# Expert with the most tokens: 128 tokens as three products of rounded parts over the whole array, and a weight ring of eleven units

**Profiler page.** How to read it: one execution, slowest core, us unless ns; L and a number is a source line. 1 busy time by engine, 2 the same in 40 slices (tenths; PEclk the granted TensorE clock), 3 DMA queues, 4 the chain that set the end, 5 groups by cost and what they waited for, 6 DMA issues and landing times.

```text
span 2393.2 us, 40486 instructions
## 1 busy us (share of the span) xinstructions
PE 2160.6 (90%) x17983; PEld 1265.1 (53%) x17983; DVE 791.8 (33%) x1537; ACT 430.3 (18%) x796; POOL 45.2 (2%) x36
## 2 busy tenths in 40 slices
PE   4999688859999998998949799999999999999896
PEld 2445567646558886766726453433334345655533
DVE  1330665656462222235245443121110211222312
ACT  2220322225331222223105210000000000000000
POOL 0000211200000000000000000000000000000000
PEclk8999899989999999999979689999999999999997
DMA  9352122341003223122140129989999999988884
GB/s 343 113 207 94 36 81 101 109 136 42 1 0 106 81 95 106 62 88 64 63 177 36 42 99 377 412 331 410 406 345 412 346 408 411 402 293 307 310 323 186
DMA packets 160514, 476.39 MB, mean 199 GB/s; under 512 B 8292, under 2 KB 34389, under 8 KB 147925
## 3 DMA queue, kind: packets, MB, share of 16 engines
q1 hardware_dynamic: 160341, 473.80, 52.6%
HBM read 472.73 MB, written 1.05 MB: 198 GB/s over the span
## 4 chain that ended last, share of the span: by engine, by line
PE 62%; DVE 6%; ACT 1%; issue 1%; DMA 1%; PEldq 0%; DVEq 0%; PEld 0%; ACTq 0%
PE ps L1319 23%; PE ps L1329 11%; PE ps L1109 10%; PE ps L781 4%; PE ps L1126 3%; PE ps L718 3%; PE ps L1293 2%; PE ps L1285 2%; PE ps L1131 1%; PE ps L1079 1%; PE ps L1028 1%; PE ps L770 1%; PE ps L1054 1%; PE ps L1214 0%; DVE mem L2511 0%
## 5 line engine op out<-in xcount | busy, mean ns | idle before, releaser
L1319 PE MATMUL ps<-mem 128*32 128x256 f32 (+3 forms) x4352 | 410.6, 411 | 6.3 <-issue 3.3
L1319 PEld LDWEIGHTS ps<-mem 128*32 128x32 f32 (+1 forms) x4352 | 183.3, 118 | 208.5 <-issue 144.7
L1329 PE MATMUL ps<-mem 128*32 128x256 f32 (+1 forms) x2240 | 272.6, 468 | 0.8 <-issue 0.8
L1497 ACT ACTIVATE mem<-ps 128x512 f32<-128x512 f32 (+7 forms) x272 | 153.0, 569 | 620.3 <-PE ps L718 293.5
L718 PE MATMUL ps<-const,mem 128*128 128x128 f32 (+3 forms) x853 | 147.5, 310 | 113.8 <-DVEq L2257 24.6
L1109 PE MATMUL ps<-r,r 128*128 128x512 f32 x1056 | 239.7, 389 | 0.5 <-DVEq L339 0.5
L1109 PEld LDWEIGHTS ps<-r,r 128*128 128x128 f32 x1056 | 198.1, 188 | 43.2 <-DVEq L339 2.1
L718 PEld LDWEIGHTS ps<-const,mem 128*128 128x128 f32 (+3 forms) x853 | 109.6, 158 | 203.9 <-issue 138.9
L1329 PEld LDWEIGHTS ps<-mem 128*32 128x32 f32 (+1 forms) x2240 | 107.7, 122 | 154.2 <-issue 125.9
L2505 DVE TENSOR_TENSOR mem<-mem,ps 128x256 f32<-128x256 f32 (+2 forms) x56 | 27.2, 518 | 471.4 <-PE ps L1319 471.3
L1860 ACT ACTIVATE mem<-ps 128x256 f32<-128x256 f32 (+2 forms) x56 | 23.4, 464 | 698.5 <-PE ps L1319 698.5
(11 more groups left out here) (297 smaller groups left out, 2149.6 us busy)
## 6 DMA issues: line engine op xcount, KB each, us to landing
mem<-in_o_exp_gate SPq DMA_DIRECT2D x112, 1024.0 KB, 11.4
mem<-in_o_exp_up SPq DMA_DIRECT2D x112, 1024.0 KB, 13.6
mem<-in_o_exp_down SPq DMA_DIRECT2D x112, 1024.0 KB, 13.9
mem<-in_e_mod_w SPq DMA_DIRECT2D x12, 2048.0 KB, 13.1
mem<-in_o_mod_w SPq DMA_DIRECT2D x12, 2048.0 KB, 9.1
mem<-in_e_ffn_gate SPq DMA_DIRECT2D x11, 1024.0 KB, 5.4
mem<-in_e_ffn_up SPq DMA_DIRECT2D x11, 1024.0 KB, 8.0
mem<-in_e_w_in SPq DMA_DIRECT2D x5, 2048.0 KB, 17.9
```

The source lines that it names most:

```text
L1319: ins = pe.matmul(ps[g.size * s:g.size * s + g.size, bank, 0:cols], xs[:, k, g.slots], w[:, kk, cols * s:cols * s + cols], start=(k == 0), ...
L1329: ins = pe.matmul(ps[g.size * o:g.size * o + g.size, bank, 0:g.ys], turned[:, g.b, j, g.size * s:g.size * s + g.size], w[:, f, g.ys * o:g. ...
L1497: return act.activation(dst, src, ACT.Copy)
```

**Timings so far.**

| | before |
|---|---|
| time, median of 3 | 2398.8 us |
| profiled execution | 2395.0 us |
| its span | 2393.2 us |
| PE busy | 2160.6 us (90%) |
| VectorE busy | 791.8 us (33%) |
| ScalarE busy | 430.3 us (18%) |
| DMA queue q1 | 473.80 MB, 52.6% of 16 engines' span |
| granted TensorE clock, mean | 0.946 |

**Computes.**

```python
def swiglu(h, w_gate, w_up, w_down):
    return (jax.nn.silu(h @ w_gate) * (h @ w_up)) @ w_down

def moe_swiglu(h, w_router, w_gate, w_up, w_down):
    logits = (h @ w_router).astype(jnp.float32)
    top_val, top_idx = lax.top_k(logits, TOP_K)
    top_w = jax.nn.softmax(top_val, axis=-1)
    ...
    for e in range(N_EXPERTS):
        out = out + gates[:, e:e + 1] * swiglu(h, w_gate[e], w_up[e], w_down[e])
    return out
```

**Patch.** The expert of 192 slots (`SPREAD`) changes in how its first 128 tokens are multiplied; its last 64 stay as they were. For the 128, every half unit of weights (128x1024) is copied by ScalarE into a rounded float32r tile (`high_r`), and VectorE subtracts that from the weights into a second one (`low_r`); there are three tiles of each. Tokens and hidden values are parted in the same way. TensorE then sums three float32r products (high by high, low by high, high by low), each of 128 token columns by 512 weight columns (256 in gate and up of the last chunk), where two blocks of two strips of float32 stood. The six tiles take the room of three slots, so that the ring has 11 slots for the static passes; it has 14 again in the loop pass. Eleven units are loaded before the experts begin, not fourteen. The gather reads another copy of the tokens, with its scale in `pick`.

```diff
+        xs_high, xs_low = (R(MO + 6528 + 1024 * n, KB, P) for n in range(2))
+        hT_high, hT_low = R(MO + 9600, 2, 4, P), R(MO + 8576, 2, 4, P)
...
-        MRING, HALF = 14, 2048
+        MRING, HALF, HIGHS = 14, 2048, 3
+        SRING = MRING - HIGHS
         wslot = [M(n * HALF, HALF) for n in range(MRING)]
+        high_r, low_r = ([R(SRING * HALF + 1024 * (HIGHS * n + m), 1024) for m in range(HIGHS)] for n in range(2))
...
-            for after, units in ((None, (0, 1, 2, 3)), ("dprep", (8, 9)), ("df", (10,)), ("ocat", (11, 12)), ("oout_made", (4, 5, 6, 7, 13))):
+            for after, units in ((None, (0, 1, 2, 3)), ("dprep", (8, 9)), ("df", (10,)), ("oout_made", (4, 5, 6, 7))):
...
-                sp.wait_ge(*nth("moe_read", n + 1 - MRING))
-                unit(n, expert[s.p], (kind, s.c, h))
+                sp.wait_ge(*nth("moe_read", n + 1 - SRING))
+                unit(static_slot(n), expert[s.p], (kind, s.c, h))
...
+            def parts_of(n, half, k):
+
+                j = 2 * SPLIT_AT[n] + half
+                pe.wait_ge(*nth("m_low", j + 1))
+                return (x[j % HIGHS][:].rearrange("p (k n) -> p k n", k=k) for x in (high_r, low_r))
+
+            def heavy_hidden(n, s, h, banks, bank_free, xs):
+
+                rows = HALF // width[s.c] // 2
+                for half in range(2):
+                    high, low = parts_of(n, half, rows)
+                    for g in s.blocks[:2]:
+                        if h == 0 and half == 0:
+                            bank_free(g)
+                        cols = g.cols(s.c)
+                        for kk in range(rows):
+                            k = (2 * h + half) * rows + kk
+                            for m, (x, w) in enumerate(((xs_high, high), (xs_low, high), (xs_high, low))):
+                                ins = pe.matmul(ps[:, banks(g.b), 0:cols], x[:, k, :], w[:, kk, cols * g.b:cols * g.b + cols],
+                                                start=(k == 0 and m == 0), stop=(k == KB - 1 and m == 2))
+                    ins.then_inc(S("m_half"), 1)
+                    g = s.blocks[2]
...
+                    for kk in range(half * rows, half * rows + rows):
+                        k = 2 * h * rows + kk
+                        for o in range(g.strips):
+                            ins = pe.matmul(ps[g.size * o:g.size * o + g.size, banks(g.b), 0:cols], xs[:, k, g.slots],
+                                            raw[:, kk, cols * o:cols * o + cols], start=(k == 0), stop=(k == KB - 1))
+                return ins
...
                     if b:
                         pe.wait_ge(*nth("m_ht", prev.count(b - 1)))
+                        if prev.p == SPREAD:
+                            pe.wait_ge(*nth("m_htl", 2 * prev.c + b))
...
+            def highs(s, kind, hs):
+
+                for h in hs:
+                    n = s.first[kind] + h
+                    j = SPLIT_AT[n]
+                    act.wait_ge(*nth(*static_landed(n)))
+                    for half in range(2):
+                        if 2 * j + half >= HIGHS:
+                            act.wait_ge(*nth("m_half", 2 * j + half - HIGHS + 1))
+                        copy(high_r[(2 * j + half) % HIGHS][:], wslot[static_slot(n)][:, 1024 * half:1024 * half + 1024])\
+                            .then_inc(S("m_high"), 1)
...
+            def lows(s, kind, hs):
+
+                for h in hs:
+                    n = s.first[kind] + h
+                    for half in range(2):
+                        j = 2 * SPLIT_AT[n] + half
+                        w = slice(1024 * half, 1024 * half + 1024)
+                        v.wait_ge(*nth("m_high", j + 1))
+                        v.tensor_tensor(low_r[j % HIGHS][:], wslot[static_slot(n)][:, w], high_r[j % HIGHS].bitcast(F32),
+                                        ALU.subtract).then_inc(S("m_low"), 1)
...
+                if s and s.p == SPREAD:
+                    lows(s, "g", range(1, s.units["g"]))
+                    lows(s, "u", range(0, s.units["u"]))
+                if prev and prev.p == SPREAD:
+                    lows(prev, "d", [0])
+                    for g in prev.blocks[:2]:
+                        turned_low(prev, g)
                 if i and s:
                     gated(s)
+                if prev and prev.p == SPREAD:
+                    lows(prev, "d", range(1, prev.units["d"]))
```

More of the change, by code:

```diff
@@ L364, in hybrid_trunk, with wview @@
         width = [F_AT[c + 1] - F_AT[c] for c in range(CHUNKS)]
-        def wview(n, kind, c):
+        def wview(slot, kind, c):
             k = 2 if kind == "d" or width[c] == 1024 else 4
-            return wslot[n % MRING].rearrange("p (k n) -> p k n", k=k)
+            return wslot[slot].rearrange("p (k n) -> p k n", k=k)
         paired = [w == 1024 for w in width]
@@ L447, in hybrid_trunk @@
         N_STEPS, ALL_BLOCKS = len(STEPS), STEPS[-1].all()
+        static_slot = lambda n: n % SRING
+        static_landed = lambda n: (f"mlanded{static_slot(n)}", 16 * (n // SRING + 1))
         STATIC_UNITS = []
@@ L454, in hybrid_trunk @@
                     STATIC_UNITS += [(kind, step, h) for h in range(step.units[kind])]
+        HEAVY = [n for n, (_kind, s, _h) in enumerate(STATIC_UNITS) if s.p == SPREAD]
+        SPLIT_AT = {n: j for j, n in enumerate(HEAVY)}
+        N_UNITS = len(STATIC_UNITS)
+        loop_slot = lambda n: list(range(SRING, MRING))[n % MRING] if n % MRING < HIGHS else static_slot(N_UNITS + n % MRING - MRING)
+        loop_landed = lambda n: 16 * (len([u for u in range(N_UNITS) if static_slot(u) == loop_slot(n)]) + n // MRING + 1)
         FIRST_STEP = [min(s.i for s in STEPS if s.p == p) for p in range(N_STATIC)] + [N_STEPS]
@@ L536, in moe_sync, with unit @@
             wg, wu, wd = (w.rearrange("e d f -> (e d) f") for w in (wg, wu, wd))
-            def unit(n, e, which):
+            def unit(slot, e, which):
                 kind, c, h = which
@@ L558, in moe_sync @@
             for n, (kind, s, h) in enumerate(STATIC_UNITS):
-                if n < MRING:
+                if n < SRING:
                     continue
@@ L571, in moe_sync @@
                     sp.wait_ge(*nth("moe_read", it * UNITS + (UNITS * N_STATIC + n + 1 - MRING)))
-                    unit(n, e, ORDER[n])
+                    unit(loop_slot(n), e, ORDER[n])
         @block.sync
@@ L1311, in hidden_turn, with hidden_product @@
                 ins.then_inc(S("m_tr"), 1)
-            def hidden_product(n, kind, c, h, g, bank, xs):
-                w, cols = wview(n, kind, c), g.cols(c)
+            def hidden_product(slot, kind, c, h, g, bank, xs):
+                w, cols = wview(slot, kind, c), g.cols(c)
                 rows = HALF // width[c]
@@ L1321, in hidden_product, with down_product @@
                 return ins
-            def down_product(n, c, h, g, bank, turned):
-                w, tiles = wview(n, "d", c), width[c] // P
+            def down_product(slot, c, h, g, bank, turned):
+                w, tiles = wview(slot, "d", c), width[c] // P
                 for f in range(2):
@@ L1334, in landed @@
             def landed(n):
-                pe.wait_ge(*nth(f"mlanded{n % MRING}", 16 * (n // MRING + 1)))
+                pe.wait_ge(*nth(*static_landed(n)))
+            def parts_of(n, half, k):
[17 more added lines that the diff above has]
+                    g = s.blocks[2]
+                    if h == 0 and half == 0:
+                        bank_free(g)
+                    raw = wview(static_slot(n), "g", s.c)
+                    for kk in range(half * rows, half * rows + rows):
[4 more added lines that the diff above has]
+                return ins
@@ new lines, in heavy_down @@
+            def heavy_down(n, s, h, bank_free):
+                tiles = width[s.c] // P
+                for f in range(2):
+                    high, low = parts_of(n, f, 1)
+                    i = 2 * h + f
+                    for g in s.blocks[:2]:
+                        if h == 0 and f == 0:
+                            bank_free(g)
+                        part, j = i // g.tiles(s.c), i % g.tiles(s.c)
+                        for m, (x, w) in enumerate(((hT_high, high), (hT_low, high), (hT_high, low))):
+                            ins = pe.matmul(ps[:, s.d_bank(g.b), :], x[:, part, j, :], w[:, 0, 512 * g.b:512 * g.b + 512],
+                                            start=(i == 0 and m == 0), stop=(i == tiles - 1 and m == 2))
+                    ins.then_inc(S("m_half"), 1)
+                    g = s.blocks[2]
+                    if h == 0 and f == 0:
+                        bank_free(g)
+                    raw = wview(static_slot(n), "d", s.c)
+                    for o in range(g.strips):
+                        ins = pe.matmul(ps[g.size * o:g.size * o + g.size, s.d_bank(g.b), 0:g.ys],
+                                        hT[:, g.b, j, g.size * part:g.size * part + g.size],
```

(91 more changed lines are left out.)

6 lines of the change are left out of this document (3 added, 3 removed).

**Predicted.** TensorE bounds the expert stage until transfers limit: about 18 us gained through pass 4, passes 5 and 6 keep their gain, less a microsecond or two at chunk starts, giving 2382 us, 2371 to 2397 in 8 cases of 10.

**Effect.** The edit cost 1.6% of the run time.

The changed kernel took 2432.37 us (median of 5, 2429.12 to 2464.29) against 2398.8 us before (median of 5, 2396.89 to 2408.42): a ratio of 1.0159, 95% interval 1.0093 to 1.0225. It is slower: by 1.4% between the medians, by 1.6% in the ratio, which is one of means and carries the run of 2464.29 us.

What follows compares the result with a forecast made beforehand.

Steps and rivals of the forecast that it cites:

- TensorE bounds, the transfers are the limit close behind: Expert stage: TensorE busy in all of every window, so time saved counts until transfers reach about 411 GB/s.
- A heavy unit falls by 0.77 us, 28 us in all: Chunks 0 to 2, 36 units: 3.5 us removed, twelve float32r products at 0.227 us added, 2.7 us a unit.
- Chunk 3 gains nothing: Last chunk's gate and up units: weight loads may set the pace of 24 products of 256 columns; counted as no gain.
- Three units less of lead cost 7.7 us once: Start of the experts: three units fewer loaded ahead, 2.55 us each, use 7.7 us of 26 us spare transfer time.
- The ring's level swings by about seven units, so eleven need not fill, and the transfers run without a break: Through pass 4: eleven slots suffice for the estimated swing per period, transfers never stop, gain there about 18 us.
- The parting hides, but for a microsecond or two at the starts: Heavy half units: subtraction about 1.1 us against some 2.1 us of TensorE work; a microsecond or two lost at chunk starts.
- Strongest way to slower: the turned hidden values' low parts make TensorE's turns wait: VectorE parts the first down unit first; waits of some 8 us a chunk would end at 2410 us; slower 0.10.

Runs made afterwards that it cites:

- TensorE kept busy: Changed kernel plus three idle products ahead of the wait for the first parts of every heavy chunk; 2424.83 us, ratio 1.0103.

**Why the prediction was wrong.**

The prediction was 2382 us, faster; the kernel took 2432.4 us. The main cause of the slower time is the ring cut from fourteen units to eleven: with ring and lead cut and all products as before, the kernel took 2419.4 us against 2398.7 us, 20.8 of the 33.6 us. Making the rounded parts cost 15.1 us more (2434.5 us with ring and parts but the old float32 products), and the three rounded products gave back 2.1 us of it, which is within noise. The gain that should have paid for this did not come: a heavy unit, meaning one 1 MB weight unit of the expert with 192 slots, took 5.17 us before and 5.20 us after. With the third product left out, which brings it to the 4.26 us that the prediction had counted, the kernel took 2393.2 us. So of the 50 us between forecast and measurement 39 hang on the heavy unit, and 11 are left for ring and parts.

In what follows, a heavy chunk is one of the four pieces (0 to 3) in which that expert's gate, up and down units are run; a light pass is another expert's run between two of them. The ring is full when all its slots hold weights not yet read, and then no transfer can start.

**TensorE bounds, the transfers are the limit close behind.** Right: before, TensorE had no idle time between 1460 and 2060 us while the transfers ran at 411 GB/s but for the heavy stretches. The ring carried the one over the other.

**A heavy unit falls by 0.77 us, 28 us in all.** Wrong, and measured against the forecast the costliest step; the unit stayed as it was, 5.17 and 5.20 us. What was taken off, 3.5 us a unit, was nearly right (two thirds of 5.17 are 3.45). The price of 0.227 us a product was taken from a long row of rounded products. Here they come in sixes between float32 strips: 1.59 us, 0.265 us each, and the float32 block behind takes 1.01 us where a third of the old half unit is 0.86 us. Moving that block behind both halves took the unit to 4.81 us, so each pair of changes costs 0.39 us, and two pairs a unit use up the whole saving; the kernel went from 2432.4 to 2420.3 us. The Trainium skill, page "TensorEngine Tiling (Array Packing)", section "Key Properties", states that changing the tiling mode drains TensorE; by that rule each pair of changes costs time, and the trace is in line with it, at 0.39 us. That run changes type and tiling together, so which of the two is paid for stays open.

**Chunk 3 gains nothing.** Right as a reading of the profile: from its start to the end the two kernels take 306.6 and 307.2 us.

**Three units less of lead cost 7.7 us once.** Too high: with ring and lead alone, chunk 0 starts 4.6 us later after the first expert product (85.3 against 80.7 us). By our estimate from the 3.1 us between, and 2.55 us a unit, the ring before had about one unit to spare there; no run shows it.

**The ring's level swings by about seven units, so eleven need not fill, and the transfers run without a break.** Wrong, and the main cause of the time above the kernel before. It was never held against the profile, in which even fourteen slots filled in every heavy chunk. The estimate rested on a unit of about 4.3 us and left out the gathers (3.7 us) and the start of the chunk. With the third product left out the unit did take 4.26 us, and still the transfers stood still for 25 us in 400, and the kernel came to 2393.2 us, not 2382. What the transfers lose while the ring is full, TensorE later waits for at the end of the light pass. The transfers stood still for 32 us before, 48 with eleven slots alone, 57 in the changed kernel, 61 with ring and parts but the old products, and the time from chunk 0 to chunk 3 grew in step: 571.3, 585.2, 591.9, 597.3 us. The same count gives 46 us for the float32 block moved behind both halves (580.6 us), 25 for two products (560.8) and 54 with TensorE kept busy (592.0). Less the standstill, that stretch takes 535 to 540 us in all seven kernels (the count covers its first 400 us): it is as long as its transfers, plus the time in which a full ring holds them.

**The parting hides, but for a microsecond or two at the starts.** Half of it was right: VectorE's subtraction takes 1.22 us and ScalarE's copy 1.06 us against 2.60 us of TensorE. At the starts, where a microsecond or two was taken off, it was sized too small: TensorE waits 3.0 to 3.2 us in three chunks and 1.3 us in the fourth, 10.4 us in all, because the ring is empty just there and copy and subtraction follow the landing in series. With the ring alone it waits 0.6 to 0.7 us at the same three starts, so the parting adds 2.5 us to each, 8.8 us with the fourth chunk. The lower clock behind two of these waits adds 2 to 3 us. Together that is about the 10.2 us by which the experts in the changed kernel take longer than with the ring alone (986.9 against 976.7 us). The Trainium skill, page "VectorE: DVE Perf Modes", section "The TRN2 errata — SBUF-src ops pay a fixed extra latency per instruction", gives (N+151)/0.96 ns for a float32 add of two tensors, by our estimate 1224 ns for 1024 elements; the trace agrees with it for the subtraction, with 1223 ns.

**Strongest way to slower: the turned hidden values' low parts make TensorE's turns wait.** The time it gave, 2410 us, was on the right side, but by another mechanism: the trace lists nobody waiting for the eight subtractions that make those low parts.

Left open: ring, parts and products were told apart as they stack, one order only, and ring and lead were always cut together; a kernel with the parts and fourteen slots was not run. The ratio of the changed kernel has a wide interval, so the 2 us between it and the float32 products behind the same parts decide nothing. From chunk 0 to chunk 3, ring and parts with the old products need 26.0 us more than before, the changed kernel 20.6 us. The lower clock behind the starts (0.83, 0.91, 0.91 in the windows of the former's first three) accounts for some 3 us of these 5.4, by the length of the first half units: 6.2 us over pace against 2.8. The rest is not settled. Nor is it shown why one execution of the changed kernel reached the experts 40.9 us later.

**What to carry to other kernels.**

Where a deep ring lets slow work and fast work share one stream of transfers, its depth is a resource like time: before slots are given away, look whether the transfers already stand still because it is full. Here three slots of fourteen, and with them three units of lead, cost 0.9%. Price a product from a stretch with the same neighbours, not from a long run of its own kind, and group the kinds. And a preparation that hides at steady state still stands in full behind every transfer that lands late.

**What the runs showed of the hardware.**

- A pair of changes between six or twelve float32r products on 128 columns of the array and float32 products on two strips of 64 cost 0.39 us.
- Behind 2.97 to 3.20 us without a product the granted clock had fallen to its lower level, 1.2 GHz, in some starts and not in others (chunk 1 of the changed kernel kept 1.00). The same eight records of float32 products then took 3.68 us where they later took 1.90 us.
- This cost the changed kernel little: 2 to 3 us of the 986.9 us of its experts, by the half units behind two starts.
